# HGRN2 output projection: halves made head by head, and three output units run inside the last recurrent head

## The edit

Each head now writes its gated output over its gate, and ScalarE and VectorE make its halves during the next head; the high half stays in memory on the chip (c_hi), the low half of the first six heads goes to DRAM (lo_scratch) and is loaded back in the last head. Three output units, each over the first seven heads, are run between the steps of the last head; the first two are evacuated by ScalarE, and their last shares are added by VectorE afterwards. The first weight block is split in place ahead of time by GpSimd, the second and third by ScalarE and VectorE inside the last head, the fourth by GpSimd after its seventh score. The last two blocks of the projection are split into unused columns of a_hi.

```diff
+        first_odd = at("first_odd_hi", [P, KC, P], W_RAW + 4096, F32R)[:], at("first_odd_lo", [P, KC, P], W_RAW, F32R)[:]
+        fourth_odd = at("fourth_odd", [P, 2, KC, P], A_HI, F32R)
+        raw_odd = {n: at(f"raw_odd{n}", [P, KC, P], home) for n, home in ((1, W_LO + 4096), (2, W_LO), (3, A_HI + 4096))}
...
+            def load_odd(n):
+                sp.dma_start(raw_odd[n][:].rearrange("p k m -> p (k m)"), block(io["w"], n0 + n)).then_inc(w_loaded[n % 2], 16)
+
+            sp.wait_ge(unit_done, LOOKBACK + FIRST_UNIT["out_odd"])
+            sp.wait_ge(lo_out, 16 * (HH - 2))
+            for k in range(HH - 2):
+                sp.dma_start(a_lo[:, k].bitcast(F32), io["lo_scratch"][k]).then_inc(lo_in[k], 16)
+                if k == 1:
+                    load_odd(1)
+            load_odd(2)
+            sp.wait_ge(w_loaded[1], 16 * ((s0 + 1) // 2 + 1))
+            load_odd(3)
+            sp.wait_ge(unit_done, LOOKBACK + FIRST_UNIT["out_odd"] + 2)
+            with sp.Fori(2, (BLOCKS - n0) // 2) as i:
...
+        def pool_in_place(pool, count, b, free_at, raw_, home):
+
+            hi, lo = home
+            pool.wait_ge(w_loaded[b], 16 * (count // 2 + 1))
+            if free_at:
+                pool.wait_ge(unit_done, free_at)
+            pool.wait_ge(w_ready, count + LOOKBACK)
+            pool.tensor_tensor(hi, raw_, bc(ones[:, 0:P], 1, KC), ALU.mult).then_inc(hi_made, 1)
+            pool.wait_ge(hi_made, count + 1)
+            pool.tensor_tensor(lo, raw_, hi.bitcast(F32), ALU.subtract).then_inc(w_ready, 1)
...
+                    if name == "out_odd":
+                        pool_in_place(pool, n0, 0, 0, w_raw[:, 0, :].rearrange("p (k m) -> p k m", m=P), first_odd)
+                        pool.wait_ge(odd_lo, 2)
+                        pool.sem_inc(hi_made, 2)
+                        pool.sem_inc(w_ready, 2)
+                        ht.wait(pool, "score7", HH - 1)
+                        pool_in_place(pool, n0 + 3, 1, LOOKBACK + u0, raw_odd[3][:], (fourth_odd[:, 0], fourth_odd[:, 1]))
+                        pool_split(pool, n0 + 4, 0, 16 * (n0 // 2 + 3), LOOKBACK + u0 + 1)
+                        pool_split(pool, n0 + 5, 1, 16 * (n0 // 2 + 3), LOOKBACK + u0 + 3)
+                        for b in range(2):
+                            pool_split(pool, n0 + 6 + b, b, 16 * (n0 // 2 + 4), LOOKBACK + u0 + 4, last_odd(b))
+                        continue
...
+        class OddOutProjection(OutProjection):
+
+            ORDER = (2, 0, 1, 3, 4, 5)
+
+            def tensor(self, pe):
+                pe.sem_inc(self.evacuated, LOOKBACK)
+                s0, act = FIRST_SPLIT[self.name], (c_hi, a_lo)
+                pe.wait_ge(out_lo, KC)
+                pe_odd_part(pe, 2, KC - 1, 0, False, True).then_inc(unit_done, 1)
+                ha.wait(pe, "ln_o", HH - 1)
+                pe_odd_part(pe, 0, KC - 1, 1, True, True).then_inc(unit_done, 1)
+                pe.wait_ge(self.evacuated, LOOKBACK + 1)
+                pe_odd_part(pe, 1, KC - 1, 0, True, True).then_inc(unit_done, 1)
+                for n in range(3, KC - self.n):
+                    pe.wait_ge(w_ready, s0 + n + 1 + LOOKBACK)
+                    pe.wait_ge(self.evacuated, LOOKBACK + n - 1)
+                    pe_unit(pe, n % 2, n % 2, range(KC), act,
+                            halves=(fourth_odd[:, 0], fourth_odd[:, 1]) if n == 3 else (w_hi[:, n % 2], w_lo[:, n % 2]))
...
-        c_out = at("c_out", [P, KC, T], R1)
+        c_hi = at("c_hi", [P, KC, T], R1, F32R)
+        c_lo = [at(f"c_lo{b}", [P, T], R1 + 33792 + (4 * b + 3) * 4 * T, F32R) for b in range(2)]
...
-                step("out", STT, c_out[:, h] if isinstance(h, int) else c_out[:, bass.ds(h, 1)].rearrange("p a t -> p (a t)"),
-                     o[:], gnorm[:, 0:1], g, ALU.mult, ALU.mult)
+                step("out", STT, g, o[:], gnorm[:, 0:1], g, ALU.mult, ALU.mult)
...
+            if not isinstance(h, int) or h:
+                act_out_high(act, h - 1, 1 - b)
             if not following:
-                act_out_half(act, 0)
+                act_odd_high(act, 1, 1)
...
+                    if following and (not isinstance(h, int) or h):
+                        act.wait_ge(out_lo, h)
+                        act.dma_start(head_row(io["lo_scratch"], h - 1), c_lo[1 - b][:].bitcast(F32)).then_inc(lo_out, 16)
...
+                    if not following:
+                        act_part_out(act, 0)
...
+                    if not following and name in ("level2", "states"):
+                        vec_odd_low(dve, *((1, 1) if name == "level2" else (2, 0)))
+                elif name == "low":
+                    if not isinstance(h, int):
+                        vec_out_low(dve, h - 1, raw[:, 1 - b, 3], c_lo[1 - b][:])
+                    elif h:
+                        vec_out_low(dve, h - 1, raw[:, 1 - b, 3], a_lo[:, h - 1])
                 elif following:
+                    if name == "t9" and not (isinstance(h, int) and h == 0):
+                        dve.wait_ge(lo_out, h * 16)
...
-        PART_AFTER = {"score2": 0, "score3": 1, "score4": 2, "score5": 3, "score6": 4, "score7": 5, "sample": 6}
-
-        def act_out_half(act, k):
+        PARTS_AFTER = {"vturn": ((0, 0), (0, 1), (0, 2), (0, 3)), "score1": ((0, 4), (0, 5)), "score2": ((0, 6),),
+                       "score3": ((1, 0), (1, 1), (1, 2)), "kturn": ((1, 3), (1, 4)), "score5": ((1, 5),), "score6": ((1, 6),),
+                       "sample": ((2, 0), (2, 1)), "stat": ((2, 2), (2, 3), (2, 4), (2, 5), (2, 6))}
+
+        def head_slice(tile_, h):
+            return tile_[:, h] if isinstance(h, int) else tile_[:, bass.ds(h, 1)].rearrange("p a t -> p (a t)")
+
+        def act_out_high(act, h, b):
+
+            hv.wait(act, "out", h)
+            act.activation(head_slice(c_hi, h), raw[:, b, 3], ACT.Copy).then_inc(out_hi, 1)
+
+        def vec_out_low(dve, h, src, dst):
+
+            dve.wait_ge(out_hi, h + 1)
+            dve.tensor_tensor(dst, src, head_slice(c_hi, h).bitcast(F32), ALU.subtract).then_inc(out_lo, 1)
+
+        def act_odd_high(act, n, slot):
+
+            act.wait_ge(w_loaded[n % 2], 16 * ((FIRST_SPLIT["out_odd"] + n) // 2 + 1))
+            act.activation(w_hi[:, slot], raw_odd[n][:], ACT.Copy).then_inc(odd_hi, 1)
+
+        def vec_odd_low(dve, n, slot):
+
+            dve.wait_ge(odd_hi, n)
+            dve.tensor_tensor(w_lo[:, slot], raw_odd[n][:], w_hi[:, slot].bitcast(F32), ALU.subtract
+                              ).then_inc(odd_lo, 1)
+
+        def act_part_out(act, u):
+
+            act.wait_ge(part_done, u + 1)
+            act.activation(t3(y[:, u]), unit(0), ACT.Copy).then_inc(part_out, 1)
+
+        def pe_odd_part(pe, u, k, slot, start, stop):
+
+            hi, lo = (first_odd, (w_hi[:, 1], w_lo[:, 1]), (w_hi[:, 0], w_lo[:, 0]))[u]
+            for t in range(3):
+                cols = slice(t * TT, (t + 1) * TT)
+                for i, (w, a) in enumerate(((hi, c_hi), (hi, a_lo), (lo, c_hi))):
+                    mm = pe.matmul(unit(slot)[:, t], w[:, k], a[:, k, cols], start=start and i == 0, stop=stop and i == 2)
+            return mm
+
+        def pe_odd_share(pe, u, k):
+
             if k == 0:
-                act.wait_ge(unit_done, LOOKBACK + FIRST_UNIT["out_odd"])
-            act.activation(a_hi[:, k], c_out[:, k], ACT.Copy).then_inc(out_hi, 1)
-
-        def vec_out_half(dve, k):
-            dve.wait_ge(out_hi, k + 1)
-            dve.tensor_tensor(a_lo[:, k], c_out[:, k], a_hi[:, k].bitcast(F32), ALU.subtract).then_inc(out_lo, 1)
+                if u == 0:
+                    pe.wait_ge(w_ready, FIRST_SPLIT["out_odd"] + 1 + LOOKBACK)
+                    he.wait(pe, "t11", HH - 1)
+                else:
+                    pe.wait_ge(odd_lo, u)
+                    pe.wait_ge(part_out, u)
+            if u == 0:
+                if k < HH - 2:
+                    pe.wait_ge(lo_in[k], 16)
+                else:
+                    pe.wait_ge(out_lo, k + 1)
+            mm = pe_odd_part(pe, u, k, 0, k == 0, u < 2 and k == KC - 2)
+            if u < 2 and k == KC - 2:
+                mm.then_inc(part_done, 1)
...
-            pe.wait_ge(out_lo, KC)
-            pe_first_unit(pe, "out_odd")(KC - 1)
-            ha.wait(pe, "ln_o", HH - 1)
```

More of the change, by code:

```diff
@@ L174, in load_log_exp, with last_odd @@
                                                          name=nc.get_next_instruction_name(), ins=[], outs=[]))
+        def last_odd(i):
+            c = TT + 2 * P * i
+            return a_hi[:, :, c:c + P], a_hi[:, :, c + P:c + 2 * P]
         def sp_weights(sp):
@@ L250, in sp_weights @@
             whole(3, 1, u0 + 2)
+            load(FIRST_SPLIT["out_odd"], FIRST_BLOCK["out_odd"], 0)
             with sp.Fori(2, AHEAD_BLOCKS // 2) as i:
@@ L255, in sp_weights @@
             s0, n0 = FIRST_SPLIT["out_odd"], FIRST_BLOCK["out_odd"]
-            with sp.Fori(0, (BLOCKS - n0) // 2) as i:
+            def load_odd(n):
```

(85 more changed lines are left out.)

## What the kernel has to compute

```python
def hgrn2_mixer(q, fz, iv, gz, lb, s0, gnorm_w):
    ...
    s_fin, o = lax.scan(step, s0.astype(f32), xs)
    ...
    o = o * lax.rsqrt(jnp.mean(o * o, axis=-1, keepdims=True) + RMS_EPS) * gnorm_w.astype(f32)
    o = o * jax.nn.silu(gz.astype(f32).reshape(bt, L, HGRN_HEADS, HGRN_DV))
    return o.reshape(bt, L, HGRN_HEADS * HGRN_DV).astype(q.dtype), s_fin
...
            proj = h @ p['w_in_odd'][idx]
            ...
            c_out, s_new = hgrn2_mixer(q, fz, iv, gz, lower_bounds[idx], s0, p['hgrn_gnorm'][idx])
            mix = c_out @ p['w_out_odd'][idx]
```

## Where the time went without the edit

| | |
|---|---|
| median of 3 runs | 2733.7 us (2733.47 to 2737.63) |
| the profiled execution, time | 2731.65 us |
| the profiled execution, span | 2729.7 us |
| TensorE busy (PE) | 2635.2 us, 97% |
| VectorE busy (DVE) | 1269.3 us, 46% |
| ScalarE busy (ACT) | 657.4 us, 24% |
| GpSimd busy (POOL) | 970.6 us, 36% |
| chain that ended last | PE 87%, DVE 8%, ACT 3% |

### Profiler output for the unedited kernel

How to read it: one execution, slowest core, us unless ns; L and a number is a source line. 1 busy time by engine, 2 the same in 40 slices (tenths; PEclk the granted TensorE clock), 3 DMA queues, 4 the chain that set the end, 5 groups by cost and what they waited for, 6 DMA issues and landing times.

```text
span 2729.7 us, 40173 instructions
## 1 busy us (share of the span) xinstructions
PE 2635.2 (97%) x16397; PEld 2516.5 (92%) x16397; DVE 1269.3 (46%) x1480; ACT 657.4 (24%) x964; POOL 970.6 (36%) x406
## 2 busy tenths in 40 slices
PE   8998999999999999999999999958999999999997
PEld 6986599999999999999999899958999999999996
DVE  3976647322222223275666666773642222222227
ACT  4113714110001001153443333451421001100102
POOL 2242352576667666500000000002434444444442
PEclk9998999999999999999999999978999999999998
DMA  4342032233333333322212121202101111111111
GB/s 147 110 87 67 1 115 98 93 140 122 131 138 138 123 126 121 126 109 101 79 64 79 56 75 67 79 23 96 47 31 47 46 46 46 46 46 38 54 47 72
DMA packets 89286, 223.80 MB, mean 82 GB/s; under 512 B 23031, under 2 KB 38584, under 8 KB 89016
## 3 DMA queue, kind: packets, MB, share of 16 engines
q1 hardware_dynamic: 69600, 178.56, 19.0%
q10 hardware_dynamic: 19576, 43.65, 4.4%
HBM read 163.41 MB, written 58.74 MB: 81 GB/s over the span
## 4 chain that ended last, share of the span: by engine, by line
PE 87%; DVE 8%; ACT 3%; issue 2%; POOL 0%; DMA 0%; DVEq 0%; ACTq 0%
PE ps L379 52%; PE ps L1812 7%; PE ps L388 7%; PE ps L496 3%; PE ps L1869 3%; PE ps L463 3%; PE ps L510 2%; DVE lev L1936 2%; ACT lev L2063 2%; PE ps L1135 1%; DVE ck L1936 1%; DVE raw L1936 1%; PE ps L1472 1%; PE ps L1910 1%; DVE cum L1936 1%
## 5 line engine op out<-in xcount | busy, mean ns | idle before, releaser
L267 POOL TENSOR_TENSOR w_hi<-w_raw,ones 128x1024 fp32r<-128x1024 f32 x138 | 333.9, 2420 | 1498.3 <-PE ps L1812 616.9
L379 PE MATMUL ps<-a_hi,w_hi 128*128 128x352 f32 x1824 | 589.0, 323 | 0.1
L379 PE MATMUL ps<-a_hi,w_lo 128*128 128x352 f32 x1824 | 585.5, 321 | 0.0
L379 PE MATMUL ps<-a_lo,w_hi 128*128 128x352 f32 x1824 | 585.0, 321 | 0.0
L756 ACT ACTIVATE sq<-ssq 128x1056 f32<-128x1056 f32 x64 | 69.7, 1089 | 1204.3 <-DVE ssq L721 1204.3
L269 POOL TENSOR_TENSOR w_lo<-w_raw,w_hi 128x1024 fp32r<-128x1024 f32 x138 | 344.7, 2498 | 10.8
L379 PEld LDWEIGHTS ps<-a_lo,w_hi 128*128 128x128 f32 x1824 | 343.6, 188 | 0.0
L379 PEld LDWEIGHTS ps<-a_hi,w_hi 128*128 128x128 f32 x1824 | 342.4, 188 | 0.4 <-DVE a_lo L1695 0.4
L379 PEld LDWEIGHTS ps<-a_hi,w_lo 128*128 128x128 f32 x1824 | 342.4, 188 | 0.0
L379 PE MATMUL ps<-h_hi,w_hi 128*128 128x352 f32 x1056 | 342.2, 324 | 0.0
L379 PE MATMUL ps<-h_hi,w_lo 128*128 128x352 f32 x1056 | 338.4, 320 | 0.0
(11 more groups left out here) (321 smaller groups left out, 4441.5 us busy)
## 6 DMA issues: line engine op xcount, KB each, us to landing
w_raw<-w SPq DMA_DIRECT2D x156, 512.0 KB, 3.5
p_raw<-w SPq DMA_DIRECT2D x32, 512.0 KB, 4.4
w_hi_scratch<-p_hi SPq DMA_DIRECT2D x32, 512.0 KB, 2.7
w_lo_scratch<-p_lo SPq DMA_DIRECT2D x32, 512.0 KB, 3.6
w_hi<-w_hi_scratch SPq DMA_DIRECT2D x31, 512.0 KB, 3.9
w_lo<-w_lo_scratch SPq DMA_DIRECT2D x31, 512.0 KB, 4.8
x_scratch<-x ACTq DMA_DIRECT2D x16, 528.0 KB, 2.9
x<-x_scratch ACTq DMA_DIRECT2D x16, 528.0 KB, 7.5
```

What stands on the lines that cost most here:

```text
L267: pool.tensor_tensor(hi, whole, bc(ones[:, 0:P], 1, KC), ALU.mult).then_inc(hi_made, 1)
L379: mm = pe.matmul(tiles[:, t], wt[:, w], at_[:, k, cols], start=(n == 0 and i == 0), stop=(n == len(ks) - 1 and i == 2))
```

## On the chip

The edit hardly moved the run time (-0.32%).

| | before | after |
|---|---|---|
| median, 11 runs each | 2733.58 us | 2724.92 us |
| lowest and highest | 2728.58, 2737.63 us | 2719.41, 2729.67 us |
| ratio after to before | | 0.9968, 95% interval 0.9957 to 0.998 |
| the profiled execution, time and span | 2731.65, 2729.7 us | 2729.67, 2727.8 us |

What follows compares the result with a forecast made beforehand. TensorE was taken as close to full through the heads, with gaps in the last. Terms -20 - 4 + 7 + 4 - 3 = -16 us, -17 with the restart, gave 2716.5 us, 8 times in 10 between 2708 and 2727 us.

Steps and rivals of the forecast that it cites:

- 14 shares of the output projection: Behind the last head: 14 shares of 1.46 us leave, many into TensorE's idle time in that head; about -20 us.
- a slow restart partly gone: Behind the last head: the slow restart there partly disappears, taking the sum from -16 to -17 us.
- the price in the heads: Heads from the second on: predecessor's 1.27 us subtraction before the second level on nearly gapless VectorE; +7 us for six heads.
- the split by GpSimd: Start of the last head: moving GpSimd's weight split away shortens VectorE's first two steps; up to 4 us back on its chain.
- shares that don't fit: In the last head: shares not fitting the gaps, or at half clock (2.9 us each), stretch it by perhaps 4 us.
- subtractions that leave: In the last head: six of seven subtractions of 1.27 us leave, two others come; about 3 us saved.

Runs made afterwards that it cites:

- the second traces: The kernels before and after, each run once more unchanged for another trace: before 2742.56 us, a single execution; after 2727.25 us, ratio 0.9943 to before.

## Looking back

### Why the prediction was right, and where its terms were off

The kernel was forecast to become 17 us faster, 2716.5 us with a range of 2708 to 2727 us; it became 8.7 us faster, 2724.9 us. Direction and range hold, the size is about half. The kernel is faster because 14 shares of the output projection left the stretch behind the last head, which shrank from 61.5 to 40.6 us; it gains less than forecast above all because the heads ahead of it became 13.3 us longer and not 7. (A share is the nine matmuls that one head feeds into an output unit. The scan is the cumulated decay, one per head; before and after were traced twice.)

**What makes it faster, as forecast.** Of 64 shares of the output projection 14 moved from the stretch behind the last head into that head. Behind the head the time fell from 61.5 to 40.6 us (forecast: -20 us, and a slow restart partly gone). With the halves made head by head but the shares left at their old places the kernel took 1.0043 of before, with the shares moved 0.9968 and 0.9943: the moved shares are the whole gain, 24 us by the traces of the last head and the stretch behind it (144.1 against 119.9 us).

**The term that was mis-sized: the price in the heads.** Each head from the second on now carries a subtraction of 1.27 us in front of its second level, on VectorE's chain, and 7 us were counted for six heads. It measured 13.3 us, the mean of two traces of each kernel. The direct part was right: the fourth score starts 0.9 us later behind the scan, 5.5 us over six heads, and TensorE's waits rose by 5.7 us. What was left out is that a stretch at half clock behind the small sample matmuls became longer: from the sample product to the statistics of the norm 9.0 us at a mean granted clock of 0.62 in place of 7.4 us at 0.77, in 6 heads of 7 in both traces of the changed kernel, in 1 and 2 of 7 in those of before. With the subtraction left out the seven intervals fell from 544.0 to 532.8 us, with it moved into a wait of VectorE's behind the fourth level to 532.9 us (before: 529.85 and 531.6 us). So 11 of the 13.3 us come from the place of one 1.25 us instruction, and at most about 2 us from the copies, stores and loads that came with it. For the direct part this is seen in each head. For the part of the clock it rests on counts: of heads 1 to 6, which carry the subtraction, 14 of 18 are long with it in front of the second level and 6 of 24 without it there. The first head carries none, and it was long in both traces of the changed kernel; that one is chance. That the clock takes part is shown by the rows; by what way a later third and fourth score makes it so, gaps in TensorE's work or the length of the head, is not settled: six matmuls added to each head of the kernel before lengthened a head by 0.5 us only, without a new gap, and made 3 of 7 long, which speaks for the length but is too little to show it.

The Trainium skill, "TensorE: Matmul & The Clock Gate", section "What's actually happening", says that activity is watched in windows that run free of the kernel, so that the point of change differs from run to run. The traces agree so far as the same head code shows either 7.4 or 9.0 us and nothing between.

**A step that failed: the split by GpSimd.** GpSimd's split of a weight block ran beside VectorE's first two steps of the last head, and moving it away was to give back up to 4 us on VectorE's chain. The split moved and the two steps of VectorE did get shorter, from 3.17 and 3.30 us to 1.25 and 1.32 us. But the scan of the last head comes 15.84 us behind its last tile against 16.15 us before, 0.3 us earlier. VectorE and ScalarE in after, in order of time:

```profile
1809.26 1.25 DVE L2027 TENSOR_TENSOR ck<-ck,lev 128x1056 f32<-128x1056 f32 x1
1810.54 1.32 DVE L2027 SCALAR_TENSOR_TENSOR raw<-ck,gnorm,raw 128x1056 f32<-128x1056 f32 x1
1812.72 1.26 DVE L2027 SCALAR_TENSOR_TENSOR ck<-raw,lev 128x1056 f32<-128x1056 f32 x1 [0.87 <-ACT lev L2153]
...
1823.08 1.26 DVE L2027 TENSOR_TENSOR raw<-raw,lev 128x1056 f32<-128x1056 f32 x1 [3.97 <-ACT lev L2153]
```

```profile
1812.71 1.28 ACT L2153 ACT_TABLE_LOAD   x1
...
1816.31 1.33 ACT L2153 ACTIVATE vtok<-ps 128x1024 f32<-128x1024 f32 x2
1817.65 1.28 ACT L176 ACT_TABLE_LOAD   x1
```

VectorE is earlier and then waits 0.87 and 3.97 us for ScalarE, whose functions, two table loads and evacuation of the transposes take as long as ever. In the kernel before, that last wait was 1.15 us:

```profile
1799.82 1.26 DVE L1936 TENSOR_TENSOR raw<-raw,lev 128x1056 f32<-128x1056 f32 x1 [1.15 <-ACT lev L2063]
```

So ScalarE's chain already ended last there, and the shorter steps of VectorE only lengthen its wait. The Trainium skill, "SBUF — State Buffer", section "Who interferes with whom", says that a VectorE instruction with two operands in SBUF contends with a GpSimd instruction that reads SBUF. The trace agrees: the same step took 3.17 us beside GpSimd's split and 1.25 us without it.

**The last head.** Forecast were +4 us for shares that don't fit, -3 us for subtractions that leave and -4 us for the split, -3 us in all. It measured -6.5 us. With the shares left at their old places it was -2.4 us; the rest came with them, by a higher clock and by their better places around the transposes (the fifth score starts 47.4 us behind the last tile in place of 49.5 us). With the subtraction left out or moved back in the six heads ahead, the last head was only 2.0 and 2.7 us shorter than before, as its two shares behind the sample step then ran at 0.30 us a matmul in place of 0.17 us. That is 2.9 us, so close to half of the 6.5 us hangs on the clock in that stretch, and the forecast had no term for it.

**The sum.** By the traces it is -20.8 us behind the last head, -6.5 us in it and +13.3 us in the intervals between scans, with 0.3 us to add as the start of the last head stands in both: -13.7 us against the forecast of -17 us. The heads missed by 6.6 us, and the last head gave 3.5 us more than forecast, so two errors of opposite sign helped the range to hold. The medians gave -8.7 us in the first comparison and -12.5 us in the second (2739.71 to 2727.25 us). The other 5 us of the first are not in these stretches. Unchanged code goes either way from trace to trace by more than that: at the first scan the first trace of after was 9 us behind that of before (1281.14 against 1272.08 us), the second traces differ by 0.7 us (1278.32 against 1277.67 us).

### What to carry to other kernels

Work moved into a stretch where the bounding engine waits is worth what it leaves behind, here 20 us, but ask what prepares it: one small instruction per pass on a chain without slack, with what came along, cost two thirds of that (13.3 us), and some 2 us were left of it when the instruction stood 17 us later, in a wait of its engine. Before counting a shortened step as gain, follow the second chain that meets it at the next wait; here ScalarE's gave 0.3 of up to 4 us. Where a loop has a stretch that falls to half clock, a delay ahead of it can cost more than its own length, here 0.9 us of delay in six heads and 13.3 us in all.

### What the runs showed that was not expected

At a granted clock of 1.00 the same matmuls run at slightly different paces. Windows over one pass of the first MLP's loop, unchanged code that TensorE fills, first before, then after (start and end, length, busy time of TensorE, its weight loads, VectorE, ScalarE and GpSimd with their instructions, granted clock, DMA share, GB/s):

```profile
606.42:698.22 91.80, 91.80 (x578) 91.51 (x577) 25.10 (x16) 8.71 (x8) 62.77 (x27) 1.00 0.36 132
```

```profile
611.82:704.26 92.44, 92.43 (x578) 92.15 (x577) 25.13 (x17) 8.72 (x8) 62.71 (x27) 1.00 0.36 131
```

0.7% more time for the same loop pass, spread evenly over its matmuls (158.9 and 160.0 ns from one start to the next, as means over 20 us windows at 700 us; up to 161.1 ns in other stretches and traces). Stretches of different pace follow each other within an execution, in every kernel traced. From 620 to 1140 us the first trace of before ran at 158.9 ns and that of after at 160.0 ns throughout, which is some 4 of the 9 us between them at the first scan. What sets the pace is open. The changed kernel's 11 runs spread over 10.3 us, more than the change is worth; 0.3% of an even kernel is read from stretches in the trace and from many runs, not from two spans.
